# Layer 1 of block 1 on 1024 of 1040 tokens, and sliding attention with query projections beside it and gate projections between head pairs

**Profile.** The page is one execution under the profiler, slowest core; times in us unless marked ns, Lnnn a source line. Parts: engine busy times, 40 slices in busy tenths (PEclk is TensorE's granted clock), DMA queues, the critical chain, the costliest instruction groups (busy, mean ns, idle before and its releaser), DMA issues. The chain is left out here.

```text
span 3467.6 us, 43564 instructions
## 1 busy us (share of the span) xinstructions
PE 3260.8 (94%) x17544; PEld 2848.6 (82%) x17544; DVE 1692.0 (49%) x2690; ACT 1219.8 (35%) x1847; POOL 1180.9 (34%) x844
## 2 busy tenths in 40 slices
PE   6999999998998999999998999989899999999997
PEld 6779999988887899999875788777787688888885
DVE  6579998453356799945425044433335321000014
ACT  5552221452265422225414254344423422222222
POOL 3316532115332373311443343211453433333232
PEclk8999999999999999999998999999999899999998
DMA  5111222204310112220231411111342111111111
GB/s 153 31 31 31 69 79 90 50 26 166 105 56 25 37 47 77 87 93 1 91 120 49 153 48 40 43 49 37 114 131 75 47 45 47 49 49 49 43 49 55
DMA packets 292157, 228.50 MB, mean 66 GB/s; under 512 B 37351, under 2 KB 266390, under 8 KB 291574
## 3 DMA queue, kind: packets, MB, share of 16 engines
q1 hardware_dynamic: 264278, 122.38, 13.1%
q0 software_dynamic: 21920, 82.13, 6.4%
q10 hardware_dynamic: 5760, 21.22, 1.5%
HBM read 175.31 MB, written 52.16 MB: 66 GB/s over the span
## 5 line engine op out<-in xcount | busy, mean ns | idle before, releaser
L668 PE MATMUL big<-H,wsp 128*128 128x348 f32 (+3 forms) x9600 | 1903.8, 358 | 61.4 <-POOL H L1784 25.6
L668 PEld LDWEIGHTS big<-H,wsp 128*128 128x128 f32 (+1 forms) x9600 | 1661.6, 190 | 270.6 <-issue 32.9
L1784 POOL TENSOR_TENSOR wsp<-raw,wsp 128x1024 fp32r<-128x1024 f32 (+2 forms) x246 | 541.6, 2202 | 1514.4 <-ACT wsp L1232 1503.5
L668 PE MATMUL big<-SP,wsp 128*128 128x512 f32 x1920 | 451.9, 395 | 0.0
L668 PEld LDWEIGHTS big<-SP,wsp 128*128 128x128 f32 x1920 | 360.2, 188 | 89.8 <-issue 0.7
L1232 ACT ACTIVATE wsp<-raw 128x1024 fp32r<-128x1024 f32 (+2 forms) x246 | 238.4, 969 | 495.5 <-PE big L668 370.4
L2486 DVE MAX8 top<-SC 128x8 f32<-128x528 f32 (+4 forms) x320 | 336.8, 1053 | 0.0
L2490 DVE MATCH_REPLACE8 SC<-top,SC 128x528 f32<-128x528 f32 (+4 forms) x320 | 334.2, 1046 | 0.0
L2645 DVE TENSOR_TENSOR X<-X,big 128x1024 f32<-128x1024 f32 (+1 forms) x26 | 29.6, 1138 | 478.0 <-PE big L668 478.0
L817 PE MATMUL small<-V,PT_a 128*128 128x64 f32 x1152 | 146.2, 272 | 0.1
L817 PEld LDWEIGHTS small<-V,PT_a 128*128 128x128 f32 x1152 | 141.3, 191 | 3.7 <-ACT PT_a L1327 0.4
(11 more groups left out here) (321 smaller groups left out, 3671.7 us busy)
## 6 DMA issues: line engine op xcount, KB each, us to landing
raw<-in_w_in SPq DMA_DIRECT2D x108, 512.0 KB, 3.9
raw<-in_w_ff SPq DMA_DIRECT2D x64, 512.0 KB, 4.0
raw<-in_w_out SPq DMA_DIRECT2D x24, 512.0 KB, 5.3
gate_b_scratch<-tm POOLq DMA_DIRECT2D x16, 522.0 KB, 3.2
gate_a_scratch<-tm ACTq DMA_DIRECT2D x16, 522.0 KB, 2.9
tm<-gate_a_scratch POOLq DMA_DIRECT2D x16, 522.0 KB, 3.8
tm<-gate_b_scratch POOLq DMA_DIRECT2D x16, 522.0 KB, 4.6
tm<-xT_scratch POOLq DMA_DIRECT2D x16, 522.0 KB, 5.3
```

What stands on the lines that cost most here:

```text
L668: mm = pe.matmul(dst(o, width), w[wp][:, k, 0:cols], rhs(xp, k)[:, t0:t0 + width], start=(k == 0 and i == 0), stop=(k == rows - 1 and i == 2))
L1784: pool.tensor_tensor(dst, src, hi.bitcast(F32), ALU.subtract).then_inc(*S.inc(name, *key))
```

**Old kernel.**

| what | value |
|---|---|
| median of 3 runs | 3468.1 us |
| the profiled execution's own time | 3469.37 us |
| its span | 3467.6 us, 43564 instructions |
| mean granted TensorE clock | 0.975 |
| TensorE matmul busy | 3260.8 us, 94% |
| TensorE weight load busy | 2848.6 us, 82% |
| VectorE, ScalarE, GpSimd busy | 1692.0 us (49%), 1219.8 us (35%), 1180.9 us (34%) |
| HBM traffic | 175.31 MB read, 52.16 MB written |

**Task.**

```python
def hybrid_layer(x, ...):                       # block 1, twice
    h = rms_norm(x, norm_g)
    q, k, v, gate_a, u_b, gate_b, q_idx, k_idx, w_idx, merge = split(h @ w_in)
    ...
    attn = indexer_sparse_attention(q, k, v, q_idx, k_idx, w_idx, k_top)
    y_a = (attn * silu(gate_a)) @ w_a
    pooled = multiscale_pool(u_b, pool_w, pool_b, pool_s)     # running means over 2 to 16 tokens
    y_b = (pooled * silu(gate_b)) @ w_b
    g_a, g_b = split(sigmoid(merge))
    return x + (g_a * y_a + g_b * y_b) @ w_out

def first_block(x, meta_tokens, ...):
    h = concatenate([meta, x], axis=1)          # 1040 tokens
    for l in range(2):
        h = hybrid_layer(h, ...)
    return h[:, 16:]

def second_block(x, ...):                       # block 2, once
    h = layer_norm(x)
    qa, ka, va, qb, kb, vb, ga, gb = split(h @ w_in + b_in)
    qb, kb = partial_rotary(qb), partial_rotary(kb)
    y_na = neighbourhood_attention(qa, ka, va, rpb) @ w_branch_na
    y_swa = windowed_gqa_with_sink(qb, kb, vb, sink) @ w_branch_swa   # 8 query heads, 2 kv heads, |i-j| <= 128
    mixed = sigmoid(ga) * y_na + sigmoid(gb) * y_swa
    ...                                         # w_out, layer norm, feed-forward
```

**Patch.** In layer 1 of block 1 the gate, branch and merge projections (`gatea`, `gateb`, `mb`, `yb`, `ma`, `ya`) are made for the 1024 tokens behind the meta tokens, in two pieces of 512 columns in place of three of 348; `u` and the keys keep all tokens. The attention of the 16 meta queries is left out in that layer. In the sliding attention of block 2, the query projection of pair c+1 runs beside the attention of pair c, the gates 9, (10, 11), (12, 13) and 14 run between the pairs and end before the attention begins, and gate 15 runs beside the last pair. The buffer of stored gates (`kept`) has two slots. The diff, cut to its core (the other engines' instructions of layer 1 follow with `v_of` and `ps_of` in place of `v3` and `ps3`):

```diff
@@ -66,7 +66,7 @@
-M2_FIRST, M2_BEFORE, M2_BESIDE = 9, (9, 11, 13, 15), (10, 12, 14)
+M2_FIRST, M2_BEFORE, M2_BESIDE = 9, ((9,), (10, 11), (12, 13), (14,)), (15,)
...
         rows_b, PT_b, Ob_b, kept = over(x_at, [("rows_b", [P, 4, 5 * P], F32), ("PT_b", [P, 2, 5, P], F32),
-                                          ("Ob_b", [P, 2, 4 * P], F32), ("kept", [P, SEQ], F32)])
+                                          ("Ob_b", [P, 2, 4 * P], F32), ("kept", [P, 2, SEQ], F32)])
...
+        def pieces_of(l):
+            return pieces1 if l < DEPTH - 1 else pieces_seq
+
+        def ps_of(l, s):
+            return ps3(s) if l < DEPTH - 1 else big[s][:, 0:SEQ]
+
+        def v_of(l, ap):
+            return v3(ap) if l < DEPTH - 1 else ap[:, META:T]
...
             loads.append((("swq", c), *wsrc(w2, 0, SWQ0 + c * P, P, 8)))
-            for m in M2_BEFORE[c:c + 1] + M2_BESIDE[c:c + 1]:
+            for m in M2_BEFORE[c] + (M2_BESIDE if c == 3 else ()):
                 loads.append((("m2", m), *wsrc(w2, 0, MG2 + m * P, P, 8)))
...
+        def last_a(l):
+
+            return -1 if l < DEPTH - 1 else 0
...
-        BESIDE_FROM = (1, 2, 4, 5, 7, 8, 10, 11)
+
+        BESIDE_FROM = (0, 0, 1, 3, 5, 7, 9, 11)
+
+        def beside_kept(job, half):
+
+            if job[0] == "m2":
+                return ("gate_kept", job[1], half)
+            return ("raw_copied", *job) if half else ("raw_copied", *job, "first half")
...
                     if beside is not None and k in BESIDE_FROM:
-                        mm = products(("m2", beside), hi_lo(H), pieces2, None, [BESIDE_FROM.index(k)],
+                        mm = products(beside, hi_lo(H), pieces2, None, [i for i, at in enumerate(BESIDE_FROM) if at == k],
                                       lambda o, width: big[o // BANK][:, 2 * BANK:3 * BANK])
                         if k == BESIDE_FROM[-1]:
-                            mm.then_inc(*S.inc("projected", ("m2", beside)))
+                            mm.then_inc(*S.inc("projected", beside))
                 free[0] = [("masked", *units[-1]["key"])]
                 free[1] = moved_events(units[-1]) + free[0]
                 free[2] = [("gated", *block_b(units[-1])), ("gated", *block_b(units[0]))]
                 if beside is not None:
                     for s in range(2):
-                        free[s].append(("gate_kept", beside, s))
+                        free[s].append(beside_kept(beside, s))
...
                 last = units[-1]
+                if last_a(l) == 0:
+                    free[0] = [("masked", *last["key"]), ("gated", "a", l, 0)]
+                    free[1] = [*moved_a(last), ("meta_moved", l, 0)]
+                    return
                 pe.wait_ge(*S.at("masked", *last["key"]))
                 pe.wait_ge(*S.at("meta_made", l, "queries"))
...
-                            mm = products(job, hi_lo(H), pieces_qi if c < 2 else pieces1, None, [k])
+                            mm = products(job, hi_lo(H), (pieces_qi, pieces_qi, pieces_of(l), pieces1)[c], None, [k])
...
-                    project(("gateb", l, g), hi_lo(H), pieces1, [("gateb_silu", l, g)])
+                    project(("gateb", l, g), hi_lo(H), pieces_of(l), [("gateb_silu", l, g)])
                 for c in range(1, 4):
-                    project(("gatea", l, c), hi_lo(H), pieces1, [("gatea_silu", l, c)])
+                    project(("gatea", l, c), hi_lo(H), pieces_of(l), [("gatea_silu", l, c)])
                     if c == 1:
                         pool_mix(3)
                 for m in range(8):
-                    project(("mb", l, m), hi_lo(H), pieces1, [("mb_sigmoid", l, m)])
-                    project(("yb", l, m), halves(QIPB), pieces1, [("yb_copied", l, m)],
+                    project(("mb", l, m), hi_lo(H), pieces_of(l), [("mb_sigmoid", l, m)])
+                    project(("yb", l, m), halves(QIPB), pieces_of(l), [("yb_copied", l, m)],
                             (lambda k: ("pool_lo", l, k)) if m == 0 else None)
                 for m in range(8):
                     claim(("ma", l, m), [("ma_sigmoid", l, m)] if m < 7 else [("gate_kept", "ma", l)], m % 2)
                     if m < 7:
-                        products(("ma", l, m), hi_lo(H), pieces1, None).then_inc(*S.inc("projected", ("ma", l, m)))
+                        products(("ma", l, m), hi_lo(H), pieces_of(l), None).then_inc(*S.inc("projected", ("ma", l, m)))
                 attention_a(l)
                 for m in range(8):
-                    project(("ya", l, m), halves_even(QS), pieces1, [("mix_gated", l, m)],
-                            (lambda k: ("attn_lo", l, -1)) if m == 0 else None)
+                    project(("ya", l, m), halves_even(QS), pieces_of(l), [("mix_gated", l, m)],
+                            (lambda k: ("attn_lo", l, last_a(l))) if m == 0 else None)
...
+            project_at(("swq", 0), [("raw_copied", "swq", 0)], 1)
+            turn_values("swv", 0, 0)
             for c in range(4):
-                project_at(("swq", c), [("raw_copied", "swq", c)], 0 if c else 1, last if c else None)
-                if c == 0:
-                    turn_values("swv", 0, 0)
-                first = ("m2", M2_BEFORE[c])
-                claim(first, [("m2_sigmoid", M2_BEFORE[c])], 1)
-                part_of(first, range(1))
-                rotate2(("swq", c), 0)
-                part_of(first, range(1, 6))
+
+
+                for i, m in enumerate(M2_BEFORE[c]):
+                    job, final = ("m2", m), i == len(M2_BEFORE[c]) - 1
+                    at = 1 if final else 0
+                    claim(job, [("m2_sigmoid", m)], at)
+                    if i == 0:
+                        part_of(job, range(1))
+                        rotate2(("swq", c), 1 - at)
+                        part_of(job, range(1, 3))
+                        if c:
+                            turn_back(last)
+                    part_of(job, range(0 if i else 3, KC))
                 for e in (("q_stacked", "swq", c), ("k_split", "swk", 0)):
                     pe.wait_ge(*S.at(*e))
                 def before_swa(k):
-                    if k in (0, 1):
-                        part_of(first, [6 + k])
-                    elif k == 3 and c == 0:
+                    if k == 3 and c == 0:
                         pe.wait_ge(*S.at("v_ready", "swv", 0))
-                last = attention([u for u in units_b["s"] if u["c"] == c], before_swa, M2_BESIDE[c] if c < 3 else None)
+                last = attention([u for u in units_b["s"] if u["c"] == c], before_swa,
+                                 ("swq", c + 1) if c < 3 else ("m2", M2_BESIDE[0]))
...
-                    act.activation(v3(tm[:, m % 2, :]), ps3(psum_of[("mb", l, m)]), ACT.Sigmoid)\
+                    act.activation(v_of(l, tm[:, m % 2, :]), ps_of(l, psum_of[("mb", l, m)]), ACT.Sigmoid)\
...
-                biased("swq", c, SWQ0, 3, "raw_copied", [("k_split", "swk", 0)] if c == 0 else [("q_stacked", "swq", c - 1)])
+                if c == 0:
+                    biased("swq", 0, SWQ0, 3, "raw_copied", [("k_split", "swk", 0)])
                 split_q2("swq", c, tm[:, 2, :], [("roped", "swq", c)])
-
-                gate_m2(M2_BEFORE[c], (c + 1) % 2, (f"attn_out{(c + 1) % 2}", 3 + c) if c else ("v_ready", "swv", 0))
+                for m in M2_BEFORE[c]:
+                    act.wait_ge(*S.at("projected", ("m2", m)))
+                    if m >= 11:
+                        act.wait_ge(*S.at(f"m2_out{m % 2}", m - 2))
+                    act.activation(kept[:, m % 2, :], ps2(psum_of[("m2", m)]), ACT.Sigmoid,
+                                   bias=b_in2[:, MG2 // P + m:MG2 // P + m + 1]).then_inc(*S.inc("m2_sigmoid", m))
+                    act.wait_ge(*S.at("m2_sigmoid", m))
+                    act.dma_start(gb_d[m - 8][:, 0:SEQ], kept[:, m % 2, :]).then_inc(*S.dma(f"m2_out{m % 2}", m))
+                    after(("m2", m))
...
-                def keep_gate(k):
-
-                    m = M2_BESIDE[c]
+                def keep_beside(k):
+
+                    job = ("swq", c + 1) if c < 3 else ("m2", M2_BESIDE[0])
+                    to, column = (tm[:, 3, :], SWQ0 // P + c + 1) if c < 3 else (kept[:, 1, :], MG2 // P + M2_BESIDE[0])
                     if k in (13, 15):
                         i = k // 15
-                        act.wait_ge(*S.at("projected", ("m2", m)))
-                        if c:
-                            act.wait_ge(*S.at("kept_out", M2_BESIDE[c - 1]))
-                        act.activation(kept[:, i * BANK:(i + 1) * BANK], big[i][:, 2 * BANK:3 * BANK], ACT.Identity,
-                                       bias=b_in2[:, MG2 // P + m:MG2 // P + m + 1]).then_inc(*S.inc("gate_kept", m, i))
-                    elif k == 20:
-                        act.wait_ge(*S.at("gate_kept", m, 1))
-                        act.dma_start(gb_d[m - 8][:, 0:SEQ], kept[:, :]).then_inc(*S.dma("kept_out", m))
-                        after(("m2", m))
-
```

(56 more changed lines are left out.)

**Predicted.** The prediction took TensorE to bound every stretch the change touches; 9 us (layer 1), 2.5 us (meta queries) and 21 us (sliding attention) summed to 32 us, so 3436 us, forecast as 3438 us for likely new gaps, range 3426 to 3454 us.

**Outcome.** Faster: a run takes 1.3% less time than it did.

The kernel after takes 3424.8 us (median of 4 runs, 3419.32 to 3429.99), the kernel before 3469.13 us (4 runs). The ratio is 0.9874, with a 95% interval of 0.9854 to 0.9894: 44 us, or 37 to 51 us, less. The profiled execution of after took 3429.99 us, the one of before 3469.37 us, so the two traces have 39.4 us of the 44 to explain.

What follows compares the result with a forecast made beforehand.

Steps and rivals of the forecast that it cites:

- 768 steps of layer 1 get 12 ns shorter each, 9 us: Layer 1 projections: two 512-column matmuls (460 ns) replace three of 348 (474 ns), some 12 ns off each of 768 steps, 9 us.
- The waits are as good as nil there: Layer 1 projections: TensorE hardly waits before the change, so all of the 9 us should count.
- The meta queries' attention is worth 2.5 us: End of layer 1's attention: 6.2 us before the first `ya` matmul shrink to 3 to 4 us, some 2.5 us gained.
- The sliding attention gives 21 us: Sliding attention: 16 us of waits, 3 us from gate 15 and 2 us from the clock go, 21 us in all.
- Of these 23 us I expect 16 to go: Sliding attention: of TensorE's waits for exponentials (14.3 us) and queries (8.9 us), 16 us were expected to go.
- the 3 us for gate 15: Last pair of the sliding attention: gate 15 running beside it fills the gaps, 3 us more.
- 2 from the clock: Sliding attention: the clock, which fell in TensorE's gaps, was to give 2 us.
- New gaps at a PSUM hand-over, 2 us: Some hand-over of a PSUM bank: new gaps are likely, moving the forecast from 3436 to 3438 us.
- The wait for the exponentials is ScalarE held by the sigmoid: First transposes of each sliding pair: the 14.3 us wait arises as the sigmoid, ahead of the exponentials, awaits the gate's last chunks.
- The wait for the queries goes since they are copied a pair earlier: First scores in the sliding attention: their 8.9 us wait goes because queries are copied a pair earlier.
- The strongest way to the other side: Sliding attention: query copies and longer ScalarE gate chain delay exponentials some 10 us per pair, giving 3476 us; chance of slower 0.02.

**Why the gain came out larger than forecast.**

**The main cause.** The 44 us come to about three quarters from the sliding attention of block 2. There the stretch from the shared key's rotation to the first output projection (`SP`) fell from 349.7 to 319.5 us. The largest part of that is that the gate projection ahead of each head pair is finished before the pair's attention begins: with that and the layer 1 part (two chunks of the projection beside the attention took the freed place in its first step), queries in their old place and nothing beside the last pair, the stretch was already 19.2 us shorter and the kernel took 3439.2 us, where the layer 1 part alone took 3458.5 us on the same chip. The gate projection beside the last pair took another 7.1 us off the stretch, all of it idle time of TensorE. Between the two lies the copying of the queries a pair earlier: that stretch was 3.9 us shorter, which is not told from chance, since two executions with equal code there differ by 4.2 us, and the kernel's median did not fall (3441.1 us).

**How the old order cost so much.** ScalarE takes its instructions in program order, and the gate's sigmoid stood ahead of the first exponential. Timeline of ScalarE in the kernel before, at the start of the second pair:

```profile
2327.26 1.12 ACT L1619 ACTIVATE tm<-big,b_in 128x1024 f32<-128x1024 f32 x1 [5.32 <-PE big L668]
2328.41 0.33 ACTq L1622 DMA_DIRECT2D gate_b_scratch<-tm  x1
2328.84 1.06 ACT L1232 ACTIVATE wsp<-raw 128x1024 fp32r<-128x1024 f32 x1 [0.46 <-ACT tm L1619]
2329.91 1.28 ACT L1249 ACT_TABLE_LOAD   x1
2331.21 0.51 ACT L1249 ACTIVATE rows_b<-rows_b,head_min 128x256 f32<-128x256 f32 x1
```

and TensorE's over the same time:

```profile
2322.12 0.51 PE L702 MATMUL big<-K,Q 128*128 128x256 f32 x2 [2.94 <-DVE Q L2134]
2322.47 2.07 PE L668 MATMUL big<-H,wsp 128*128 128x512 f32 x6
2324.33 0.63 PE L702 MATMUL big<-K,Q 128*128 128x256 f32 x2
2324.76 3.84 PE L668 MATMUL big<-H,wsp 128*128 128x512 f32 x12
2331.95 0.41 PE L720 MATMUL big<-ident,rows_b 128*128 128x128 f32 x2 [3.35 <-ACT rows_b L1249]
```

The first scores are there at 2322.6 us, but ScalarE, which has idled since it loaded the sigmoid's table, stays idle until the gate's last chunk (5.32 us in all). Then come the sigmoid, the store's issue, a weight split and the table load, and the exponential starts 3.95 us after the sigmoid did. TensorE has one more chunk for that time and then idles. Afterwards the sigmoid starts while the scores are made (2308.4 and 2308.2 us in the second pair), and no transpose waits for an exponential. To tell ScalarE's order from TensorE's, the gate's last two chunks were put back into the attention, which made the stretch 19.7 us longer than in after and brought 12.9 us of this wait back. With only the sigmoid moved behind two exponentials in that kernel, the wait fell to 2.7 us and the stretch by 9.8 us. So ScalarE's order is shown as about half of what the unfinished gate costs. The other half is where the two chunks stand: the first transposes then waited 3.0 us for the PSUM bank that the sigmoid empties, and the first scores 4.2 us for the queries.

The Trainium skill, in "PSUM — Partial Sum Buffer", section "Engine vs sequencer instructions", has the queues of ScalarE, VectorE and GpSimd as strict first in, first out; these rows agree. "ScalarE: Activation LUTs" of the Trainium skill, section "What ACT_TABLE_LOAD costs", measures 1283 ns for a load and about 1380 ns of drain with it. The load's 1.28 us is what the row has; the drain is not seen here, as the exponential starts 0.02 us behind the load, and the measurement decides.

**Point by point.**

- *768 steps of layer 1 get 12 ns shorter each, 9 us.* Right in size: 8.3 us from the first index score to the attention, for 654 steps, which is 12.7 ns each. In part this is luck. The forecast's own 474 and 460 ns are 14 ns apart, which would be 10.8 us, and TensorE's busy time did fall by 9.0 us there, 13.8 ns a step; 0.7 us of new idle time took the rest back. The 96 steps of `ya` gave 0.3 us in place of 1.2: busy time fell by 1.4 us, and TensorE's waits for split weights rose from 1.3 to 2.6 us. "The waits are as good as nil there" was read from one full window and failed: TensorE idled 15.5 us of the 448 us up to the attention in before, and `ya` was not bound by TensorE. VectorE waited there for the stored gates to come back, as long after as before; that this also held back GpSimd's weight splits is a reading of the order of its instructions, and no run tests it. Timeline of VectorE in before:

```profile
1728.27 1.25 DVE L2504 TENSOR_TENSOR tm<-big,tm 128x1044 f32<-128x1044 f32 x1 [4.68 <-DMA tm<-gate_b_scratch]
```

and in after:

```profile
1716.16 1.23 DVE L2561 TENSOR_TENSOR tm<-big,tm 128x1024 f32<-128x1024 f32 x1 [4.69 <-DMA tm<-gate_b_scratch]
```

- *The meta queries' attention is worth 2.5 us.* It was 2.2 us, from the last full block's turn to the first `ya` matmul. With only the layer 1 part of the change the kernel took 11.5 us less (7.6 to 15.3), where the forecast had 9 and 2.5 us.
- *The sliding attention gives 21 us.* This is the step that failed: it gave 30.1 us. "Of these 23 us I expect 16 to go" took off 7 us without a row for it, and all 23.2 us went. With the 3 us for gate 15, which was worth 7.1 us, 19 us of idle time were to go and 24.1 us did. "2 from the clock" was 6.0 us: the same matmuls took 317.0 us busy before and 311.1 us after. Up to 3 us of that can be chance, as equal code differed by 2.8 us. The time of 3424.8 us lies 1 us under the range of 3426 to 3454 us; no other term of the sum missed by more than the 2 us kept for new gaps.
- *The wait for the exponentials is ScalarE held by the sigmoid.* Right: in the kernel with the gate's last chunks back in the attention, moving only the sigmoid let the wait fall from 12.9 to 2.7 us.
- *The wait for the queries goes since they are copied a pair earlier.* Wrong reason. With the queries in their old place and the gate finished ahead it went from 8.9 to 0.3 us; with early queries and the gate's last chunks in the attention 4.2 us stayed, 2.6 of them in the last pair, whose queries were copied a pair earlier. What covers the way from rotation to split queries is the number of chunks behind the rotation, seven against five.
- *New gaps at a PSUM hand-over, 2 us.* None came; TensorE's idle time in the stretch is 8.9 us.
- *The strongest way to the other side*, longer chains on ScalarE that delay every pair's exponentials: nothing of it is seen. No transpose of after waits for an exponential, and ScalarE is busy for 138.2 of the 320 us.

What the traces leave open: the profiled execution of after is the slowest of its four, 5 us over the median, so 5 us of the 44 have no trace. Of the 39.4 us that have one, 30.1 are the sliding stretch and 10.6 lie in layer 1 from the first index score to the last `ya`; 1.7 us came ahead of that, in code that did not change, and 2.9 us went back in one drop of the clock. The median with the last gate projection made ahead of the last pair is 16.3 us over after's, and only 7.1 us of that are found in the stretch.

**What to carry to other kernels.**

Before a latency chain (scores, exponential, transposes) begins, look at what stands in program order on the engine in its middle, not only at what TensorE does: a fill-in job whose result that engine must take away first delays the chain by the job's end, its own work, and the table load between two functions. Put such a job's end ahead of the chain, and fill the chain with work whose result is taken late. When gaps of several microseconds go, allow for the clock as well, but with a wide margin: from before to after 24.1 us less of idle time came with 6.0 us less of busy time, while the last 7.1 us of idle time, those of the last pair, went without any change in busy time (310.6 us both times).

**What the runs showed of the hardware.**

- A matmul of 348 columns with its weight load takes 158 ns in a full stretch, one of 512 columns 230 ns. The three of 348 cost 474 ns and the two of 512 460 ns. The 20 fewer columns would be 8 ns of the 14 at 2.4 GHz, which is an estimate; that one matmul less is the rest is not shown. In the window of 348 columns the weight loads are busy for the full 40 us as well (32.2 us in the one of 512), so the traces do not say which of the two sets the 158 ns.
- The same gap in the same code does not always cost the same. Behind the 2.7 us gap ahead of the output projections of layer 1 the granted clock of the next 10 us read 1.00 in before and in two other runs, 0.83 in one, and 0.66 in after and in two others. The 294 matmuls behind the gap took 68.2 to 68.3 us in the first three, 69.8 us in the fourth and 71.0 to 71.1 us in the last three: 2.9 us between executions of equal code. The window of the run with the gate's last chunks in the attention, against the one of after shown with the result:

```profile
1743.00:1753.00 10.00, 7.26 (x32) 5.59 (x31) 1.23 (x1) 1.90 (x2) 4.10 (x4) 1.00 0.47 156
```

- Kernels that share all code outside the sliding stretch still differ by up to 9 us there (3101 to 3110 us). Such drops of the clock are a part of it, and the rest is not traced. Two executions with equal code inside the stretch differed by 4.2 us too, 2.8 of them busy time, so a marked stretch narrows the chance but does not remove it.
